# Hybrid two-layer encoder on eight cores: x read once in quarters, wide Q products, a packed half tile of values, the causal mask added to the bias, and halo scores in three products

## What was changed

- x is read once, in sixteen pieces (four pairs of tiles by four quarters of the rows of the weights), and the eight V groups of the first stage are computed quarter by quarter. The squares are taken from the same pieces on ScalarE and VectorE, added on GpSimd and summed over the partitions by matmuls with a column of ones. The weighting with g moves into the hi and lo instructions. The inverse root is a power on GpSimd instead of ScalarE's Sqrt and a reciprocal.
- A Q group of 24 matmuls of 192 columns becomes 8 of 192 columns and 8 of 384, in which one stationary tile meets hi and lo side by side; VectorE adds the two halves.
- Of the first tile of an A window only half the tokens are used; its V group becomes packed: 16 matmuls instead of 24.
- In the halo steps, the four score products of a chunk become three: the two heads' lo parts share one, with keys that are copied together by DMA (`KH`).
- For own rows in B windows, the matmul that adds the causal mask goes; GpSimd adds the mask to the bias row once for each step.
- The lists of the order of work are written anew for all engines.

```diff
+BOTH = 2
+WIDE_TERMS = ((LO, HI), (HI, BOTH))
...
-STAT_BATCHES = ((0,), (1,), (2, 3), (4, 5), (6, 7))
+DUOS, QUARTERS = NT // 2, 4
+STAT_BATCHES = ((0, 1), (2, 3), (4, 5), (6, 7))
+SQUARED = {"scalar": (0, 2), "vector": (1, 3)}
...
-idle V.0.6:a V.0.6:b V.0.7:a V.0.7:b V.0.0:a V.0.0:b V.0.1:a V.0.1:b V.0.2:a V.0.2:b V.0.3:a V.0.3:b V.0.4:a V.0.4:b
-V.0.5:a V.0.5:b Q.0.0:a Q.0.0:b roots.0 Q.0.1:a Q.0.1:b roots.1 roots.2 K.0.0:a K.0.0:b K.0.1:a K.0.1:b cumulate
...
+idle V.0.6:a V.0.7:a V.0.0:a V.0.1:a V.0.2:a V.0.5:a V.0.3:a V.0.4:a V.0.6:b V.0.7:b V.0.0:b V.0.1:b V.0.2:b V.0.5:b
+V.0.3:b V.0.4:b V.0.6:c V.0.7:c V.0.0:c V.0.1:c V.0.2:c V.0.5:c V.0.3:c V.0.4:c V.0.6:d V.0.7:d V.0.0:d V.0.1:d
+V.0.2:d V.0.5:d V.0.3:d first.sums.0 first.sums.1 V.0.4:d first.sums.2 first.sums.3 Q.0.1:a Q.0.1:b Q.0.0:a roots.0
+Q.0.0:b roots.1 roots.2 K.0.2:a K.0.2:b K.0.0:a K.0.0:b cumulate K.0.1:a K.0.1:b K.0.3:a K.0.3:b G.0.1:a scores.0.0
...
-first.weigh.0 first.weigh.1 first.lo.0 first.split.0 first.weigh.2 first.split.1 first.split.2 first.split.3
+first.split.0 first.lo.0.0 first.lo.1.0 first.lo.2.0 first.square.1.0 first.lo.3.0 first.split.1 first.lo.0.1
+first.lo.1.1 first.square.3.0 first.lo.2.1 first.square.1.1 first.lo.3.1 first.split.2 first.square.3.1 first.lo.0.2
...
-zeros lo.1.0 lo.1.1 lo.2.0 fold lo.2.1 ones lo.3.0 pack lo.3.1 lo.4.0 lo.4.1 lo.5.0 lo.5.1 lo.6.0 lo.6.1 lo.7.0 lo.7.1
+first.add.0.1 first.add.1.1 first.add.2.1 first.add.3.1 first.add.0.2 first.add.1.2 first.add.2.2 first.add.3.2
+first.add.0.3 first.add.1.3 first.add.2.3 first.root.0 first.add.3.3 first.root.1 zeros first.root.2 fold first.root.3
+lo.2.0 lo.2.1 ones lo.3.0 lo.3.1 lo.4.0 lo.4.1 pack mask.0.0 mask.0.1 short mask.0.3 mask.0.4 lo.5.0 lo.5.1 lo.6.0
...
-x.0 x.1 first.0 x.2 first.1 first.2 first.3 x.3 rows.0 rows.1 x.4 x.5 x.6 x.7 rows.2 rows.3 rows.4 load.1 rows.5
-rows.6 square rows.7 load.2 load.3 pads load.4 sums bias.0.0 bias.0.1 load.5 bias.0.3 halo.0 load.6 bias.0.4 bias.1.0
+first.0 x.0.0 x.1.0 x.2.0 x.3.0 first.1 x.0.1 x.1.1 x.2.1 x.3.1 first.2 x.0.2 x.1.2 x.2.2 x.3.2 first.3 x.0.3 x.1.3
+x.2.3 square x.3.3 load.1 load.2 load.3 pads load.4 sums bias.0.0 load.5 bias.0.1 keys.0.0 bias.0.3 load.6 bias.0.4
+halo.0 keys.0.1 load.7 load.8 bias.1.0 bias.1.1 load.9 keys.1.0 bias.1.2 bias.1.3 bias.1.4 load.10 keys.1.1 halo.1
...
+                moving = hT0[:, :, k, token_range(gr)] if b == BOTH else hT0[:, b, k, token_range(gr)]
+                return w[:, a, k, P * pair:P * pair + P], moving
...
-            terms = ((HI, HI), (HI, LO)) if packed(gr) else TERMS
-            per = len(gr.ks) * len(terms)
+            terms = ((HI, HI), (HI, LO)) if packed(gr) else WIDE_TERMS if gr.what == "Q" else TERMS
+            per, parts = len(gr.ks) * len(terms), parts_of(gr.what, gr.n)
             before = None
-            for m in range(per // 2 * part, per // 2 * (part + 1)):
+            for m in range(per // parts * part, per // parts * (part + 1)):
...
+                products = bank_of(gr)[:, 0:width(gr)]
+                if b == BOTH:
+                    products = bank_of(gr)[:, 0:2 * width(gr)].rearrange("p (x t) -> p x t", x=2)
+                mm = nc.tensor.matmul(products, lhsT, rhs, start=(m == 0), stop=(m == per - 1))
...
+                wait(dve, s_kq, rooted(gr))
+                nc.vector.tensor_reduce(QS[:], j[:, 0:2 * QR_TOKENS].rearrange("p (x t) -> p t x", x=2),
+                                        mybir.AxisListType.X, ALU.add).then_inc(s_qsum, 1)
+                dve.wait_ge(s_qsum, sum(g.what == "Q" for g in GROUPS[:gr.g]) + 1)
+                nc.vector.scalar_tensor_tensor(tokens, QS[:], -0.125, R[:, token_range(gr)],
...
+                rows = slice(HD, P) if short(gr) else slice(0, P)
+                ins = nc.scalar.activation(V[kind][rows, gr.i - FIRST_TILE[kind], :, HI, :], by_head(j[rows, 0:CB]),
+                                           ACT.Copy, scale=rstd[rows, gr.i:gr.i + 1])
...
+        def first_square(eng, d, q):
+            ks, rows, tokens = unit(d, q)
+            each = slice(ks.start, ks.stop)
+            done = s_sq[squared(d)]
+            eng.wait_ge(s_x[d][q], 16)
+            if q > 1:
+                eng.wait_ge(s_added, added_number(d, q - 1))
+            if squared(d) == "scalar":
+                nc.scalar.activation(square_place(d, q)[:], rows[:, each, :], ACT.Square).then_inc(done, 1)
+            else:
+                nc.vector.tensor_tensor(square_place(d, q)[:], rows[:, each, :], rows[:, each, :], ALU.mult).then_inc(done, 1)
+        def pool_add(d, q):
+            pool.wait_ge(s_sq[squared(d)], square_number(squared(d), d, q))
+            if q > 1:
+                pool.wait_ge(s_added, added_number(d, q - 1))
+            nc.gpsimd.tensor_tensor(SUMS[d][:], SUMS[d][:], SQ[d][:], ALU.add).then_inc(s_added, 1)
+            if q == QUARTERS - 1:
+                pool.wait_ge(s_added, added_number(d, q))
+                nc.gpsimd.tensor_tensor(SUMS[d][:, 0, :], SUMS[d][:, 0, :], SUMS[d][:, 1, :], ALU.add).then_inc(s_whole, 1)
+        def sum_columns(d):
+            return bank_of(GROUP[f"V.0.{FIRST_TILES[2 * d]}"])[:, CB + 8:CB + 10]
+        def pe_sums(d):
+            pe.wait_ge(s_whole, d + 1)
+            if d == 0:
+                pe.wait_ge(s_zero, 2)
+            for n in range(2):
+                mm = nc.tensor.matmul(sum_columns(d)[:, n:n + 1], SUMS[d][:, 0, P * n:P * n + P], column[:],
+                                      start=True, stop=True)
+            mm.then_inc(s_ss, 1)
...
+        def act_first_hi(d, q):
+            ks, rows, tokens = unit(d, q)
+            act.wait_ge(s_x[d][q], 16)
+            for k in ks:
+                ins = nc.scalar.activation(hT0[:, HI, k, tokens], rows[:, k, :], ACT.Copy, scale=g0[:, k:k + 1])
+            ins.then_inc(s_hhi, 1)
...
-        def dve_weigh(n):
-            t = FIRST_TILES[n]
-            dve.wait_ge(s_x[t], 16)
-            for ks in first_parts(n):
-                part = xt0[t][:, ks, :]
-                nc.vector.tensor_tensor(part, part, g0_wide[:, ks, :], ALU.mult).then_inc(s_xgd, 1)
-        def dve_first_lo(n):
-            t = FIRST_TILES[n]
-            for part, ks in enumerate(first_parts(n)):
-                hi = hT0[:, HI, ks, P * t:P * t + P]
-                dve.wait_ge(s_hhi, hlo_number(n, part))
-                nc.vector.tensor_tensor(hT0[:, LO, ks, P * t:P * t + P], xt0[t][:, ks, :], hi.bitcast(F32),
-                                        ALU.subtract).then_inc(s_hlo, 1)
+        def dve_first_lo(d, q):
+            ks, rows, tokens = unit(d, q)
+            dve.wait_ge(s_hhi, unit_number(d, q))
+            for k in ks:
+                ins = nc.vector.scalar_tensor_tensor(hT0[:, LO, k, tokens], rows[:, k, :], g0[:, k:k + 1],
+                                                     hT0[:, HI, k, tokens].bitcast(F32), ALU.mult, ALU.subtract)
+            ins.then_inc(s_hlo, 1)
...
+        def pool_root(batch):
             a = columns(batch)
-            dve.wait_ge(s_sqrt, batch + 1)
-            nc.vector.reciprocal(r0[:, a], sd[:, a]).then_inc(s_norm, 1)
-            dve.wait_ge(s_norm, 5 * batch + 1)
-            each = [slice(n, n + 1) for n in range(a.start, a.stop)]
-            for n in each:
-                ins = nc.vector.tensor_scalar(nt1[:, n], r0[:, n], r0[:, n], var[:, n], ALU.mult, ALU.mult)
-            ins.then_inc(s_norm, 2)
+            pool.wait_ge(s_norm, 5 * batch + 1)
+            nc.gpsimd.tensor_tensor(r0[:, a], var[:, a], power[:, 0:a.stop - a.start], ALU.pow).then_inc(s_norm, 1)
...
-                diagonal = kind == "B" and j0 + nj == nk
-                products = [(head, hl) for head in ((h,) if i else (h, h + 1)) for hl in range(2)]
-                for head, hl in products:
-                    mm = nc.tensor.matmul(o, queries(head, hl, i), KX[:, head, P * (k0 + j0):P * (k0 + j0 + nj)],
-                                          start=((head, hl) == products[0]),
-                                          stop=((head, hl) == products[-1] and not diagonal))
+                diagonal = kind == "B" and i == 0 and j0 + nj == nk
+                keys = slice(P * (k0 + j0), P * (k0 + j0 + nj))
+                if i:
+                    products = [(queries(h, hl, i), KX[:, h, keys]) for hl in range(2)]
+                else:
+                    products = [(queries(head, HI, i), KX[:, head, keys]) for head in (h, h + 1)]
+                    products.append((QB[:, h // 2, :], KH[h // 2][:, keys]))
+                    pe.wait_ge(s_kh[h // 2], 32 * (w + 1))
+                for n, (lhsT, rhs) in enumerate(products):
+                    mm = nc.tensor.matmul(o, lhsT, rhs, start=(n == 0), stop=(n == len(products) - 1 and not diagonal))
                 if diagonal:
-                    mm = nc.tensor.matmul(S[c % 2][:, P * (nj - 1) + (0 if i else HD):P * nj],
-                                          identR[:], triR[:] if i else tripR[:], start=False, stop=True)
```

(100 more changed lines are left out.)

325 lines of the change are left out of this document (159 added, 166 removed).

## The computation

```python
def layer_ab(x, norm_g, w_in, rel_bias, f_bias, w_out):
    h = rms_norm(x, norm_g)                       # x * rsqrt(mean(x*x) + 1e-6) * g
    qa, ka, va, qb, kb, vb, f_logit, gate = split_cols(h @ w_in, ...)
    log_f = log_sigmoid(f_logit + f_bias)
    ya = chunked_relbias_attention(qa, ka, va, rel_bias)   # own chunk and the 8 before
    yb = forgetting_attention(qb, kb, vb, log_f)           # all keys s <= t, decay cumsum(log_f)
    return x + (concatenate([ya, yb]) * silu(gate)) @ w_out

def layer_c(x, norm_g, w_in, sinks, w_out):
    q, k, v, gate = split_cols(rms_norm(x, norm_g) @ w_in, ...)
    y = sliding_window_sink_gqa(rope(q), rope(k), v, sinks)  # own chunk and the one before
    return x + (y * silu(gate)) @ w_out

out = rms_norm(layer_c(layer_ab(x, ...), ...), norm_f)
```

## Where the time went without the edit

| what | value |
|---|---|
| median of 3 runs (lowest to highest) | 378.71 us (378.27 to 379.27) |
| profiled execution: span of its slowest core, core 1 | 377.4 us |
| spans of the eight cores in it | 370.6 to 377.4 us |
| mean granted TensorE clock by core | 0.975 to 0.985 |
| TensorE busy | 354.4 us (94%), 2,478 matmuls |
| VectorE, ScalarE, GpSimd busy | 242.1, 219.4, 157.2 us |
| moved by DMA | 53.42 MB |
| chain that ended last | PE 81%, DMA 9%, DVE 4%, ACT 3% |

### Profiler output for the unedited kernel

One profiled execution on the slowest core, in us unless ns is written; L12 is line 12 of the kernel. 1 busy time (PEld: TensorE's weight loads), 2 busy tenths in 40 slices (PEclk: granted clock), 3 DMA queues, 4 the chain that ended last, 5 costly groups with the idle time before them and its releaser, 6 DMA issues.

```text
span 377.4 us, 6792 instructions; the slowest of 8 cores (370.6 to 377.4 us)
## 1 busy us (share of the span) xinstructions
PE 354.4 (94%) x2478; PEld 333.0 (88%) x2478; DVE 242.1 (64%) x645; ACT 219.4 (58%) x438; POOL 157.2 (42%) x127
## 2 busy tenths in 40 slices
PE   6699999999999999999999999999999999949992
PEld 5599988999999999999889999999988898839881
DVE  3898759645366555433726773554886987855865
ACT  3569882654485356323337464454676769947953
POOL 0004544500574536420055023654617259736990
PEclk9699999999999999999999999999999999996997
DMA  7999820606522265105413460427697689990301
GB/s 200 317 330 331 224 75 5 220 4 150 156 89 81 23 133 155 30 0 164 117 57 111 121 125 10 133 43 199 172 243 174 183 221 259 257 332 23 125 17 56
DMA packets 19985, 53.42 MB, mean 142 GB/s; under 512 B 5472, under 2 KB 7520, under 8 KB 19952
## 3 DMA queue, kind: packets, MB, share of 16 engines
q1 hardware_dynamic: 19808, 52.96, 50.8%
q10 hardware_dynamic: 144, 0.03, 0.0%
HBM read 51.64 MB, written 0.56 MB: 138 GB/s over the span
## 4 chain that ended last, share of the span: by engine, by line
PE 81%; DMA 9%; DVE 4%; ACT 3%; issue 1%; SPq 1%; DVEq 0%; ACTq 0%
PE J L721 58%; PE PV L1108 6%; PE T L1015 6%; PE S L1084 5%; DMA WRRAW<-in_w_out 3%; DMA WRAW<-in_w_in 3%; DMA WVFRAW<-in_w_first 3%; PE S L721 2%; PE T L721 2%; DVE L L1160 1%; PE PV L1122 1%; PE PV L1379 1%; PE PV L721 1%; DVE KX L858 1%; ACT W L627 1%
## 5 line engine op out<-in xcount | busy, mean ns | idle before, releaser
L632 POOL TENSOR_TENSOR W<-WRAW,W 128x1024 fp32r<-128x1024 f32 x45 | 108.1, 2419 | 139.7 <-ACT W L627 139.3
L721 PE MATMUL J<-W,hT 128*128 128x256 f32 x792 | 104.8, 289 | 0.9 <-DVE W L632 0.8
L721 PE MATMUL J<-hT,W 128*128 128x512 f32 (+2 forms) x576 | 101.1, 331 | 0.0
L721 PEld LDWEIGHTS J<-W,hT 128*128 128x128 f32 x792 | 99.5, 195 | 1.5 <-DVE W L632 1.0
L721 PEld LDWEIGHTS J<-hT,W 128*128 128x128 f32 x576 | 88.3, 189 | 7.2
L627 ACT ACTIVATE W<-WRAW 128x1024 fp32r<-128x1024 f32 x48 | 49.4, 1054 | 4.9 <-DMA WRAW<-in_w_in 4.8
L1020 ACT ACTIVATE PT<-T 128x512 fp32r<-128x512 f32 (+2 forms) x56 | 24.6, 486 | 25.3 <-PE T L1015 21.3
L1128 ACT ACTIVATE L<-L,negm 128x640 f32<-128x640 f32 (+2 forms) x24 | 23.3, 970 | 22.5 <-DVE negm L1160 22.5
L808 ACT ACTIVATE KX<-J 64x512 fp32r<-64x512 f32 (+1 forms) x32 | 16.8, 526 | 28.1 <-DVE J L735 27.9
L1024 DVE TENSOR_TENSOR PT<-T,PT 128x512 fp32r<-128x512 f32 (+2 forms) x56 | 28.6, 546 | 2.6 <-ACT PT L1020 2.4
L632 POOL TENSOR_TENSOR WR<-WRRAW,WR 128x1024 fp32r<-128x1024 f32 x11 | 26.1, 2397 | 8.0 <-ACT WR L627 8.0
(11 more groups left out here) (192 smaller groups left out, 549.8 us busy)
## 6 DMA issues: line engine op xcount, KB each, us to landing
WRAW<-in_w_in SPq DMA_DIRECT2D x48, 512.0 KB, 6.6
WRRAW<-in_w_out SPq DMA_DIRECT2D x16, 512.0 KB, 7.2
xt<-in_xt SPq DMA_DIRECT2D x8, 512.0 KB, 12.0
XN<-in_x_rows SPq DMA_DIRECT2D x8, 512.0 KB, 12.0
BIAS_B<-cum_forget SPq DMA_DIRECT2D x8, 512.0 KB, 6.7
HK<-in_ext_bias SPq DMA_DIRECT2D x8, 192.0 KB, 4.1
WVFRAW<-in_w_first SPq DMA_DIRECT2D x4, 264.0 KB, 10.2
X<-in_x_rows SPq DMA_DIRECT2D x2, 512.0 KB, 6.7
```

The lines of the kernel that those rows point to most:

```text
L632: eng.tensor_tensor(parts[LO], raw, parts[HI].bitcast(F32), ALU.subtract)\
L721: mm = nc.tensor.matmul(bank_of(gr)[:, 0:width(gr)], lhsT, rhs, start=(m == 0), stop=(m == per - 1))
```

## Measured

Slower: a run takes 7.5% more time than it did.

The changed kernel takes 406.09 us as the median (405.33 to 408.93), where the kernel before took 378.6 us: 1.075 times, with an interval of 1.0701 to 1.0798. Slower by 27.5 us; the forecast was 363.5 us. A few executions ran some per cent longer, with a lower clock on the cores of one die; no time or ratio here uses them.

A forecast was written before the change was run, and what follows sets the result against it. TensorE, busy for 94% of the span, was taken to bound all but the start. Gains of 5.5 (start) + 3.4 + 2.1 + 3.8 + 0.5 (products) = 15.3 us gave 363.4; predicted 363.5 us, range 359.5 to 369.0.

The forecast's parts named there:

- the sum of the start: Start of the kernel: V from about 8 us, four VectorE quarters in 23.5 us, Q at 33.3 us, 5.5 us gained.
- TensorE bounds the kernel, so a removed matmul shortens it by what it adds: From the first V group on, waits run through TensorE's matmuls, busy 94% of the span; each one removed saves its added time.
- The start: V begins near 8 us: First stage: with weights loaded first and pieces of 256 KB, V matmuls start at about 8 us instead of 14.27.
- VectorE paces the start at 5.9 us a quarter, Q at 33.3 us, 5.5 us gained: First stage: per quarter one split, eight lo parts of about 0.475 us and two squares; Q formerly began at 38.82 us.
- The products: 3.4, 2.1, 3.8 and 0.5 us: TensorE savings: eight wide Q groups 3.4, two V groups 2.1, sixteen halo score products 3.8, eight mask matmuls 0.5 us.
- The halo term: Halo steps: sixteen score products removed at about 0.235 us each, 3.8 us gained.
- Extra work and key copies lie off the path: Sums of Q on VectorE, masks on GpSimd and key copies were said to lie off the path.
- The strongest way to be slower: At every window GpSimd additions, queued splits and copied keys stall TensorE, its clock falls: over 16 us, 380 us; slower 0.03.

## Looking back

### Why the prediction was wrong

It forecast 363.5 us and a gain of 15.3; measured were 406.1 us, 27.5 slower. The main cause is the new start with its squares and roots on GpSimd: with start and roots put back as they were, the kernel took 382.6 us, so 23.5 of the 27.5 us are theirs. The step with the most time in it that failed is the sum of the start: it had no term for GpSimd's additions, which made VectorE's lo parts slower, nor for the roots.

- *TensorE bounds the kernel, so a removed matmul shortens it by what it adds.* This step failed most widely. It was read off a trace in which TensorE was 94% busy, as if that share were fixed. The other engines had little slack beside it: with the wide Q products and the packed half tile alone, under the old order of work, 5.5 us of matmuls went and the time stayed (ratio 1.0018, 0.9989 to 1.0047). Its trace shows new waits for VectorE in the place of the matmuls: up to 2.64 us in the first Q stage, with a granted clock of 0.63 behind it, and 0.55, 1.06 and 0.97 us in the windows after, where TensorE was busy for 3.3 us less and only 0.7 us were gained.
- *The start: V begins near 8 us.* Right, 8.83 us.
- *VectorE paces the start at 5.9 us a quarter, Q at 33.3 us, 5.5 us gained.* VectorE did pace it, but at another speed, and the additions on GpSimd were left out of the sum: Q began at 49.9 us, 16.6 later than forecast. The price of a lo part (the rest of an operand behind its rounded part) came from an instruction that read PSUM, 0.475 us; unhindered it took 0.42, so that price was not the fault. Beside GpSimd's additions of squares the 32 lo parts took 23.2 us, 0.725 each. With twelve of the sixteen additions left out (the norm is then another) they took 14.5 us, Q began at 36.2 us and the kernel took 393.2: the additions cost 12.9 us. The prediction priced each engine's queue by itself and never asked what VectorE and GpSimd do to each other. The Trainium skill, page "SBUF — State Buffer", section "Summary: rules for kernel authors", has the rule that of such a pair the second to issue blocks until the first has finished; the trace agrees (four lo parts in 5.75 us beside four additions in 6.53). Even with these additions left out and the roots back on ScalarE and VectorE, the first scores came at 75.0 us, before the change at 70.4: the 5.5 us were not there to gain.
- *The roots* had no term. With the roots back on ScalarE and VectorE the kernel took 396.3 us, 9.8 less, some 7 of it between the last window and layer 1. There GpSimd had stood still for 7.06 us waiting for a variance while the weight splits queued behind, and then two steps of the root on VectorE, of one column each, took 2.34 and 2.20 us beside those splits, against 0.16 each without them. With both causes taken away it took 385.9 us.
- *The products: 3.4, 2.1, 3.8 and 0.5 us* for wide Q, half tile, halo scores and mask. The halo term was too large: a halo step's six products took 1.22 us on the chain where eight had taken 1.63, and 0.94 against 1.17 in the two windows with fewer keys, together 2.6 us for the eight steps. More than that, the effect was missing. Under the old order of work all four together came to a ratio of 1.0173, the first two to 1.0018: the mask on GpSimd waited in a queue behind a weight split, and a step of scores waited 4.89 us for it. Under the new order they came to 1.0118, where the new order with the old products stood at 1.0137.
- *Extra work and key copies lie off the path.* Wrong: the masks lie off it by duration and on it by their place in an in-order queue, and TensorE waited 1.66 us for a key copy.
- *The order of work* was taken as neutral. The kernel before with nothing but the new lists took 383.6 us (ratio 1.0137, 1.0091 to 1.0182): in window 1 a weight load came behind three bias loads, each of which waited for GpSimd.
- *The strongest way to be slower* named additions, queued splits, copies and a falling clock, at 380 us, and gave "slower" 3 chances in 100. All four were seen, but not as it had them: the loss lay in the start and before layer 1 and not at every window, and neither VectorE's long instructions nor the order of work was in it. The chance was far too small for a change that rewrote four engines' queues.

### What to carry to other kernels

When work moves to an idle engine, price it by what it shares, not by its own duration. Here these were the access to SBUF that VectorE and GpSimd had in turns, and the in-order queue in which a short instruction waits for its input while everything behind it waits too. A TensorE that is 94% busy can be a balance and not a bound; take matmuls away and look for which engine must now be faster, since a gap can cost twice, once as a wait and once as clock. Change the order of work and the work itself in separate steps: here the order alone cost 1.4%. And compare the same stage on all cores before reading a difference of 1 or 2 us from one of them.

### What the runs showed of the hardware that was not expected

- A VectorE instruction with two SBUF inputs on 128x2 elements lasted 2.31 and 2.26 us beside GpSimd splits of about 2.3 us, and 0.16 us without; the wait is recorded inside its duration, so it shows up as a slow instruction and not as an idle engine.
- The granted clock fell to 0.50 from 44 to 52 us, the level of 1.2 GHz, though TensorE was busy again: it had been idle for about half of the eight microseconds before 44 us. With the wide Q products and the half tile alone, it was 0.63 over the 4 us in which an idle stretch of 2.64 us ended. The Trainium skill, page "TensorE: Matmul & The Clock Gate", section "Part 1: The HAM clock gate", says that the array runs at half clock unless recent activity has released it; the traces agree.
- A power of one or two columns on GpSimd took 0.55 to 0.72 us, and ScalarE's Sqrt 0.20 us, with a table load of 1.28 us ahead of it at layer 1.
